# Page keys turned in another bank, and the sample rows finished inside the output projection

### Which function is being tuned?

```python
def page_step(carry, p):                      # 32 pages of 128 positions, for each of 8 sequences
    phys = page_table[:, p]
    k, v = mla_keys(ckv_pool[layer, phys], kr_pool[layer, phys], pos, w_ukv, kh_norm)
    s = jnp.einsum('bqhd,bkhd->bhqk', q, k)   # key = 64 columns from the latent, 32 rotated ones
    return update(carry, s, v), None          # running maximum, sum, weighted values
...
o_b = attend(q, k, v).reshape(B, T, MLA_VW) * jax.nn.silu(g_b)
y = jnp.concatenate([o_a, o_b], axis=-1) @ w_out
return x + y, ...
```

### What does the change do?

1. The rotated keys are turned into columns 256 to 383 of the rotated scores' bank `prs`, which holds 256 columns of scores. The pages alternate the two banks of `pc` by themselves. The key turn of group g waits for `add_rope(g - 2)`; `rope(g)` waits for `keep_keys(g + 1)`.
2. `page_out` and the even output projection become one stage, `finish_even`, with four raw weight buffers. Its value products stand behind tile 0, the last turn behind tile 2; the tile of the sample rows, the ninth, waits for them.
3. Semaphores of a stage are given back: `retire` at the end of seven stages clears them on GpSimd, in runs of neighbouring numbers, and lets them be used again one stage later.
4. In the odd projection the raw buffers are numbered by chunk (the offset was 8, so it is the same buffer).

What the diff leaves out of `finish_even`: residuals in, results out and the products of a tile are as in `project_out`; TensorE's 16 transposes of `ACC` stand ahead of tile 0, its 32 value products where it waits for `acc_kept`, its 4 transposes of `ob` where it waits for `gated`; VectorE copies the turned sums to `OT` behind the eight low parts, then makes the low part of x tile 1, then for each tile the sum and the low part of x two tiles on, behind tile 0 the gate, and behind tile 2 the copy into `big`.

```diff
+    def retire(self, first):
+        done, self.own = self.own[first:], self.own[:first]
+        for handle in self.cleared:
+            self.nc.release_semaphore(handle)
+        self.spare, self.cleared = sorted(self.spare + [handle.num for handle in self.cleared]), done
...
+        for first, last in runs:
+            self.nc.gpsimd.sem_clear(range(first, last))
...
-        def bank(g, j):
-            return pc[((GP + 1) * g + j + 1) % 2]
+        turned_keys = prs[:, GP * HQ:GP * HQ + P]
...
                 def turn_keys(g):
                     pe.wait_ge(rotated, g + 1)
-                    if g >= 1:
-                        pe.wait_ge(low_kept, GP * g - 1)
-                    pe.transpose(bank(g, -1)[:, 0, :], krr[:, g % 2, :], c.ident[:, :]).then_inc(kr_turned, 1)
+                    if g >= 2:
+                        pe.wait_ge(rope_added, g - 1)
+                    pe.transpose(turned_keys, krr[:, g % 2, :], c.ident[:, :]).then_inc(kr_turned, 1)
 
                 def turn(p):
                     g, j = p // GP, p % GP
                     if j == 0:
                         pe.wait_ge(pages_in[g % KR], IN * (g // KR + 1))
-                    if j == 1:
-                        pe.wait_ge(krT_kept, g + 1)
-                    elif p:
-                        pe.wait_ge(low_kept, p if j == 0 else p - 1)
+                    if p >= 2:
+                        pe.wait_ge(low_kept, p - 1)
                     for k in range(2):
-                        mm = pe.transpose(bank(g, j)[:, k, :], cp[:, g % R, j, k * P:(k + 1) * P], c.ident[:, :])
+                        mm = pe.transpose(pc[p % 2][:, k, :], cp[:, g % R, j, k * P:(k + 1) * P], c.ident[:, :])
                     mm.then_inc(turned, 1)
 
                 def rope(g):
-                    pe.wait_ge(krT_kept, g + 1)
+                    pe.wait_ge(krT_kept, min(g + 2, NG))
...
+def finish_even(c, d, big, wk, ACC, w, residual, result):
+    kc, RAW = KC, 4
...
+            def _(sp):
+                sp.dma_start(gb[:, :], d["gb"][SEQ:TOK, :]).then_inc(gb_in, 16)
+                for k in range(kc):
+                    if k >= RAW:
+                        sp.wait_ge(w_low, k - RAW + 1)
+                    sp.dma_start(raw[:, k % RAW, :], w[k * P:(k + 1) * P, :]).then_inc(w_in[k % RAW], 16)
...
+            def _(pe):
+                pe.wait_ge(weighed, 1)
...
+                for t in range(TILES):
...
+                    if t == 0:
+                        pe.wait_ge(acc_kept, 1)
...
+                    if t == 2:
+                        pe.wait_ge(gated, 1)
...
+            def _(dve):
+                step(dve, dve.reciprocal(rden[:, :], ACC[:, 1:, KVL]))
+                dve.tensor_tensor(ACC[:, 1:, 0:KVL], ACC[:, 1:, 0:KVL], over(rden[:, :], 2, KVL), ALU.mult)\
+                   .then_inc(weighed, 1)
+                x(0)
+                for k in range(kc):
+                    dve.wait_ge(w_high, k + 1)
+                    split_low(dve, wl[:, k, :], raw[:, k % RAW, :], wh[:, k, :]).then_inc(w_low, 1)
+                dve.wait_ge(acc_turned, 1)
...
```

More of the change, by code:

```diff
@@ L108, in __init__ @@
     def __init__(self, nc, ctx):
-        self.nc, self.ctx, self.made, self.kept = nc, ctx, 0, {}
+        self.nc, self.ctx, self.kept = nc, ctx, {}
+        self.own, self.cleared, self.spare = [], [], []
         self.dve_steps = Steps(self.sem("dve_steps"))
@@ L118, in sem @@
     def sem(self, name):
-        self.made += 1
-        return self.ctx.enter_context(self.nc.semaphore(name))
+        handle = self.nc.alloc_semaphore(name=name, num=self.spare.pop(0) if self.spare else None)
+        self.own.append(handle)
+        return handle
     def shared(self, name):
@@ L125, in shared @@
             self.kept[name] = self.sem(name)
+            self.own.pop()
         return self.kept[name]
+    def retire(self, first):
[3 more added lines that the diff above has]
+        self.spare, self.cleared = sorted(self.spare + [handle.num for handle in self.cleared]), done
+        runs = []
+        for n in sorted(handle.num for handle in done):
+            if runs and runs[-1][1] == n:
+                runs[-1][1] = n + 1
+            else:
+                runs.append([n, n + 1])
+        for first, last in runs:
+            self.nc.gpsimd.sem_clear(range(first, last))
     def sb(self, ctx, name, shape, dt=F32, side="left"):
@@ L297, in project_even @@
 def project_even(c, d, xh, xl, cqk, ga, gla_in):
+    first_sem = len(c.own)
     nc = c.nc
@@ L444, in _ @@
                         high()
+    c.retire(first_sem)
 def gla_decay(c, d, qk, fa, qm, km, et):
+    first_sem = len(c.own)
     nc = c.nc
@@ L1708, in page_out @@
         gb = c.sb(ctx, "gb_s", [NS, VW])
+        py = [c.ps(ctx, f"out0_py{i}", [P, 2, 512]) for i in range(2)]
         p4 = c.ps(ctx, "po_4", [P, 2, 512])
@@ new lines, in _, with x @@
+            @block.scalar
+            def _(act):
+                def x(t):
+                    if t >= 2:
+                        act.wait_ge(made, t - 1)
+                    if t == PT:
+                        act.wait_ge(sample_made, 1)
+                    split_high(act, xh[:, t % 2, :, 0:rows(t)], big[:, :, cols(t)]).then_inc(x_high, 1)
+                x(0)
+                for k in range(kc):
+                    act.wait_ge(w_in[k % RAW], 16 * (k // RAW + 1))
+                    split_high(act, wh[:, k, :], raw[:, k % RAW, :]).then_inc(w_high, 1)
+                for t in range(1, TILES):
+                    x(t)
@@ L1746, in _ @@
                                            p4[:, k, :].rearrange("p (b h q) -> p h b q", b=NB, h=HM))
[L1747 to L1752, removed]
+                last.then_inc(acc_kept, 1)
+                x(1)
+                for t in range(TILES):
+                    r = rows(t)
+                    dve.wait_ge(made, t + 1)
+                    dve.wait_ge(x_in[t % 2], 16 * (t // 2 + 1))
+                    if t >= 2:
+                        dve.wait_ge(stored[t % 2], 16 * (t // 2))
+                    dve.tensor_tensor(y[0:r, t % 2, :], py[t % 2][0:r, :, :].rearrange("p a n -> p (a n)"),
+                                      xs[0:r, t % 2, :], ALU.add).then_inc(summed, 1)
+                    if t + 2 < TILES:
+                        x(t + 2)
+                    if t == 0:
+                        dve.wait_ge(gb_in, 16)
+                        dve.wait_ge(valued, 1)
+                        dve.tensor_tensor(ob[:, :], pv[0:NS, :], gb[:, :], ALU.mult).then_inc(gated, 1)
+                    if t == 2:
+                        dve.wait_ge(ob_turned, 1)
+                        dve.tensor_copy(big[:, 4:8, SEQ:TOK], px[:, :, :]).then_inc(sample_made, 1)
 def project_out(c, layer, kc, w, xT, residual, result):
```

114 lines of the change are left out of this document (79 added, 35 removed).

### Where does the old version spend its time?

One profiled execution on the slowest core, in us unless ns is written; L12 is line 12 of the kernel. 1 busy time (PEld: TensorE's weight loads), 2 busy tenths in 40 slices (PEclk: granted clock), 3 DMA queues, 4 the chain that ended last, 5 costly groups with the idle time before them and its releaser, 6 DMA issues. The chain is left out here.

```text
span 2153.3 us, 30654 instructions
## 1 busy us (share of the span) xinstructions
PE 1799.6 (84%) x10530; PEld 1512.1 (70%) x10530; DVE 1058.9 (49%) x1992; ACT 748.7 (35%) x1590; POOL 305.5 (14%) x506
## 2 busy tenths in 40 slices
PE   4999995458879965999999999996696699999499
PEld 3977883334557752988888888885485698988387
DVE  4101102775656753575675666675322665555521
ACT  6212213323422321544444444443203255545300
POOL 1000000212300000322232222220001212221000
PEclk9999997788989975999999999998897799999799
DMA  4201110111010010322122122120323210110421
GB/s 125 74 10 32 49 42 33 22 23 57 7 41 1 1 37 27 87 70 59 46 75 62 48 70 67 46 66 1 120 98 108 53 45 23 43 44 22 140 78 50
DMA packets 128586, 113.07 MB, mean 53 GB/s; under 512 B 47665, under 2 KB 112002, under 8 KB 128322
## 3 DMA queue, kind: packets, MB, share of 16 engines
q1 hardware_dynamic: 128018, 111.14, 17.7%
q10 hardware_dynamic: 432, 0.20, 0.0%
HBM read 97.54 MB, written 13.76 MB: 52 GB/s over the span
## 5 line engine op out<-in xcount | busy, mean ns | idle before, releaser
L1500 PE MATMUL pg_k<-keys_queries,latents_high 128*128 128x288 f32 x2048 | 379.1, 307 | 0.0
L1500 PEld LDWEIGHTS pg_k<-keys_queries,latents_high 128*128 128x128 f32 x2048 | 298.1, 190 | 0.4 <-issue 0.4
L1614 DVE TENSOR_REDUCE ss<-sq_p 128x8 f32<-128x512 f32 x256 | 175.1, 684 | 175.7 <-ACT sq_p L1565 175.3
L1942 PE MATMUL rg_z<-x_odd_high,rg_w_parts 128*128 128x364 f32 (+1 forms) x960 | 242.9, 333 | 14.5 <-POOL rg_w_parts L190 14.5
L1565 ACT ACTIVATE sq_p<-pg_k 128x512 f32<-128x512 f32 x256 | 152.9, 597 | 241.7 <-PE pg_k L1500 241.7
L1500 PE MATMUL pg_k<-keys_queries,latents_low 128*128 128x288 f32 x1024 | 220.3, 296 | 0.0
L1942 PEld LDWEIGHTS rg_z<-x_odd_high,rg_w_parts 128*128 128x128 f32 x960 | 171.9, 190 | 16.3 <-issue 15.7
L1500 PEld LDWEIGHTS pg_k<-keys_queries,latents_low 128*128 128x128 f32 x1024 | 164.7, 189 | 0.0
L1942 PE MATMUL rg_z<-x_odd_low,rg_w_parts 128*128 128x364 f32 (+1 forms) x480 | 158.7, 331 | 0.0
L1807 PE MATMUL out_py<-out_w_high,out_x_high 128*128 128x512 f32 x324 | 103.0, 399 | 48.2 <-DVE out_w_low L190 48.2
L383 PE MATMUL pz<-w_even_high,x_even_high 128*128 128x512 f32 (+5 forms) x360 | 134.2, 373 | 9.8 <-DVE w_even_low L190 3.2
(11 more groups left out here) (345 smaller groups left out, 3231.5 us busy)
## 6 DMA issues: line engine op xcount, KB each, us to landing
cp<-in_cache_ckv SPq DMA_DIRECT2D x256, 128.0 KB, 2.0
w_even<-in_w_in_even SPq DMA_DIRECT2D x32, 256.0 KB, 2.6
wu<-in_w_in_odd SPq DMA_DIRECT2D x10, 512.0 KB, 4.1
wg<-in_w_in_odd SPq DMA_DIRECT2D x10, 512.0 KB, 5.0
out_w<-in_w_out_odd SPq DMA_DIRECT2D x10, 512.0 KB, 3.6
norm_xs<-in_x_p SPq DMA_DIRECT2D x8, 512.0 KB, 3.5
kr<-in_cache_kr SPq DMA_DIRECT2D x256, 16.0 KB, 1.8
out_w<-in_w_out_even SPq DMA_DIRECT2D x8, 512.0 KB, 3.3
```

What stands on the lines that cost most here:

```text
L1500: mm = pe.matmul(pk[p % 2][:, a, 0:WIDE + HQ // 2], w[:, p % CS, k, :], WQ[:, b % 2, k, s, a, :], start=(m == 0 and k == 0), stop=(m == 2 ...
L1614: dve.tensor_reduce(ss[:, p // NPG % 2, p % NPG, :], sq[:, p % 2, :, :], X, ALU.add).then_inc(summed, 1)
L1942: mm = pe.matmul(pz[z][:, j, 0:m], w[:, k, :], x[:, k, t0:t0 + m], start=(k == 0 and part == 0), stop=(k == KC - 1 and part == 2))
```

### How long did it take before?

| | us |
|---|---|
| three runs | 2153.6, 2163.84, 2160.46 (median 2160.46) |
| profiled execution | 2155.07, its span 2153.3 |
| TensorE busy | 1799.6 (84% of the span) |
| VectorE, ScalarE, GpSimd busy | 1058.9, 748.7, 305.5 |
| page loop, pages' products | about 860 to 1485 |
| page turn to page turn, nothing waited for | 1.81 (1343.24 to 1345.05) |
| `squares`, `high`, scores' copy, keys' copy, mean of one (ScalarE) | 0.60, 0.39, 0.22, 0.29 |
| `low`, `sums`, `add_rope`, mean of one (VectorE) | 0.42, 0.68, 0.41 |
| GpSimd's wait for the first rotary keys, from 848.1 | 7.5 |
| `page_out` | 1514.3 to 1525.6 |
| even output projection, a tile after tile 0 | 10.3 |

### Faster or slower?

Faster: a run takes 2.3% less time than it did.

The changed kernel takes 2110.65 us (median of four runs, 2105.16 to 2114.79) against 2160.43 (2153.6 to 2163.84): ratio 0.9771, 95% interval 0.9747 to 0.9796. That is 49.8 us less where 51 were forecast; 2107 was said and 2093 to 2128 allowed. The profiled execution is the slowest of the four, 2114.79, span 2113.0, 40.3 us less than the span before. So the median answers to the forecast and the profile seems not to. The stages say where the rest is.

A forecast was written before the change was run, and what follows sets the result against it. TensorE's queue was taken to bound the page loop (busy 575.5 of 620 us). Gains of 29 (key turns), 4.5 (cold clock) and 18 (finish and projection) less 0.5 (clears) made 51: forecast 2107 us, range 2093 to 2128.

The forecast's parts named there:

- The old delay of key turns: Page loop: page turns behind key turns wait for VectorE's low part; 51.9 us lost in all before the change.
- the new one: Page loop: key turns would wait for VectorE's addition of the rotated scores two groups back; 22.0 us lost in all.
- loop idle near 22 us: Sign expected in the profile after: TensorE's idle time in the page loop near 22 us of about 586.
- Cold stretches: Page loop: about 3 us at 1.2 GHz after three of seven 2.33 us holes would vanish, gaining 4.5 us.
- The rotated scores' wait for the key copy: Page loop: rotated scores wait for ScalarE's key copy; at most 0.2 us in one group a sequence, 1.4 in all.
- Finish and projection: Sample finish merged with even projection: earlier weight requests start tile 1 sooner, gaining 18 us, bounds 10 and 20.
- Clears: Semaphore clears on GpSimd at the end of seven stages: cost taken as 0.5 us.
- The base: Starting time for the subtraction: profiled execution 2155.1 gives 2104, median 2160.5 gives 2109.5; 2107 said between them.
- A: Rival, page loop: shared bank keeps the loss at 40 to 50 us instead of 22; 2133 us, chance 0.13.
- B: Rival, even projection: tile 0 stays at 1.2 GHz as chunks trickle, gain 10 not 18; 2115 us, chance 0.12.
- C: Rival, page loop: rotated scores wait 1.3 us for ScalarE's key copy in each of 62 groups; 2171 us, chance 0.03.
- D: Rival, page loop: VectorE keeps up, so the new loss is under 8 us; 2091 us, chance 0.10.

The follow-up runs named there:

- the two old-loop experiments: Changed kernel with the old key turning put back: 2148.9 us; kernel before with only the semaphore clears and reuse added: 2159.9 us.
- add_early: Changed kernel with VectorE's addition of the rotated scores moved ahead of the same page's sums: 2103.97 us, ratio 0.9692 to before.

### Why was the prediction right?

**The old delay of key turns** (51.9 us) and **the new one** (22.0), the heart of it. Against an unstalled period the key turns now lose 0.91, 0.62, 0.24, 1.01 and 0.22 us at pages 6, 10, 14, 18 and 22 (forecast 0.93, 0.78, 0.21, 0.80, 0.19), 3.0 a sequence against 2.9, and 0.22 a group in the first sequence against 0.2. From key turn to key turn a sequence takes 75.0 us, before 79.1, 4.0 less against 4.05. It was right because the wait was read from where the additions end in the old timeline and then moved by what VectorE could follow; page 10 shows this second step. Two terms miss by about 0.2 a sequence and cancel, which is luck: page 18 loses more, page 10 less. One sign was put in the wrong unit: "loop idle near 22 us" took loss for idle. In the new loop page 10's loss of 0.62 shows as 0.42 of idle, page 18's 1.01 as 0.71, and the losses of 0.2 show as none, so that 22.8 us of loss by the periods stand beside 15.8 of idle.

**Cold stretches** (4.5 us): right. Three of seven before, none after, and the two old-loop experiments had three each as well. The three cold groups took 11.63, 11.94 and 11.93 us and the others 10.34 or 10.35, 4.5 us together. Together with the delay 33.5 were forecast and 33.0 came.

**The rotated scores' wait for the key copy** (at most 0.2): nothing of it is in the waits.

**Finish and projection** (18 us): right in kind, a little too large. From the stage's start to tile 1 it is 16.8 by the two timelines. Tile 1 to the odd norm gives 0.9 back (100.9 before, 101.8 now; 0.3 was forecast), and the way from the last key turn to the stage is 0.6 longer, so this pair has 15.3 in the table; the mean of the three profiles without the part against the eight with it and four buffers is 16.6. The first steps came as worked out: first low part done 6.4 us after the start (forecast 6.8), chunk 4's at 12.4 (12.6), value products 2.08 (1.9). The term that was mis-sized is the pace of the last chunks. I let them be low 1.25 us apart and the last one 17.8 us after the start; they were low at 14.3, 16.7 and 19.1, because ScalarE waited for their DMAs (1.33 and 1.40 us in the rows above), and the tile's end hangs on the last one. A smaller slip: I took 6 x 0.21 = 1.26 for a chunk's products, from 1552.39 to 1553.65, and 1553.65 is the start of the next tile's weight load; its first product starts at 1553.87. It counts only in the last chunk, where nothing is left to wait for.

**Clears** (0.5 us): nothing measured in time; the value is inside the interval, and 0 would have been as good.

**The base.** I split the difference between the profiled execution and the median, and guessed that cold stretches made the scatter. That was wrong: each profile of the old loop has three of them. The scatter that was found lies in the recurrent layer, 289 to 302 us with the same code, and there in VectorE beside GpSimd; that of the loop's start was not traced to a cause. The median alone was the better base: 2160.5 - 51 = 2109.5, against 2110.65 measured.

**The rivals.** A (shared bank brings the delay back): out, 22 us of loss and not 40 to 50. The Trainium skill, PSUM — Partial Sum Buffer, section "PSUM bank collisions raise a hardware error", asks for the order within the bank that makes this wait. No run here leaves the guard out, so what it protects from is not shown; its price is: the key turn starts 0.14 to 0.15 us after the addition's end in the rows above, and add_early shows that about half of the loss (12.1 of 22.8 us) is a matter of where the addition stands in VectorE's list. B (projection cold): out, the clock was full 4 us after the first product. C (scores wait for ScalarE, slower): out, no wait of that kind is in the list. D (no new delay): out, though two swapped calls go most of the way to it (22.8 us of loss to 10.7, where D had under 8).

### What carries over to other kernels?

When a resource is swapped, price the new wait by where its releaser ends in the old timeline, then ask whether that releaser's engine has the idle time to follow as the waiter comes earlier. An instruction that others wait for belongs ahead of work of the same step that nobody waits for: two calls swapped gave 12 us after a change had made the addition a gate. And before explaining a profile's total, align its stages with those of a second profile of the same code.

### What did the runs show of the hardware?

- VectorE's 128x64 three-operand instruction took 0.28 us alone and 2.25 beside GpSimd's 128x1024 subtraction, or 0.94 beside its cast; a 128x3 copy took 0.16 alone and up to 1.0. GpSimd pays too: its cast took 1.04 us alone and up to 2.13, its subtraction 2.35 and 3.21. In all ten profiles with the old order the 2.25 came where GpSimd's split began 2.15 us ahead of the last small instruction, the 0.94 where it began 0.9 to 1.3 us ahead, and the 0.28 where it began after it. One wait that kept the two apart gave 17.5 us in the layer (282.5 against 300.0).
- After a hole of 2.33 us in a dense stretch TensorE ran at 1.2 GHz for about 3 us in nine cases of 21, from its return or up to 1.4 us behind it; after holes of 1.07 us and less in the loop, never.
- A wait for two semaphores can be put down to the wrong engine when both moved within 0.03 us. Swapping two instructions on the other engine told them apart, and so does the time at which the named engine's awaited result was ready (8.4 us or more before).
